# Two heads' scores as 64-row tiles, key norms in the exponential's scale, and a class order for queries and values

### What does this kernel compute?

```python
h = rms_norm(x, norm_g[layer]) * (1.0 + scale) + shift
proj = h @ w_in                       # 1024 -> 3 groups * (q, k, v) * 1024 + z 1024
for g, (window, dilation) in enumerate(((128, 1), (512, 4), (2048, 16))):
    q = rms_norm(qkv[:, :, g, 0], q_norm[g])        # over the 64 of a head
    k = rms_norm(qkv[:, :, g, 1], k_norm[g])
    v = qkv[:, :, g, 2]
    # query t sees the keys t - j*dilation, j = 0 .. window // dilation
    s = (q . k) * 64 ** -0.5 - slope * distance
    o, lse = softmax over the window, and its log denominator
o = sum over g of softmax(lse)[g] * o[g]
x = x + gate * ((o * silu(z)) @ w_out)
```

### What does the change do?

The two heads of a pair are scored together every second item: the keys' and queries' tiles hold head 0 in rows 0 to 63 and head 1 in rows 64 to 127, each score matmul takes 64 rows, and the heads alternate, into banks 4 and 5. Queries have one scaled tile. Keys are copied without a norm; GpSimd squares them, small matmuls with the squares as weights give the sums with keys on the partitions, and the root goes into the exponential as its scale, one exponential for each key block. The key gain is folded into the query's. Queries, the gate, the values' sums and the hidden state of the second layer stand in class order (position mod 4 first), and the views on both sides are changed to match. Projections go round three banks, and bank 3 is for the norms. Weighted values come three items behind the scores instead of two. Transfers of weights are issued from the same GpSimd loop as the key squares.

```diff
-ITEMS = [(kind, 0, r) for r in range(4) for kind in "qkv"]
-ITEMS += [(kind, g, 0) for g in (1, 2) for kind in "qkv"]
+ITEMS = [(kind, 0, r) for r in range(4) for kind in "kqv"]
+ITEMS += [(kind, g, 0) for g in (1, 2) for kind in "kqv"]
 ITEMS += [("z", 0, r) for r in range(4)]
-ITEMS += [(kind, g, r) for r in (1, 2, 3) for g in (1, 2) for kind in "qkv"]
+ITEMS += [(kind, g, r) for r in (1, 2, 3) for g in (1, 2) for kind in "kqv"]
...
-PACKS = []
-for _h in range(2):
-    for _p in range(8):
-        PACKS.append((_h, 0, None, [(kb, 256 if kb < 15 else 128, 256 * (kb % 2)) for kb in (2 * _p, 2 * _p + 1)]))
+PAIRS = []
+for _p in range(8):
+    PAIRS.append((0, None, [(kb, 256 if kb < 15 else 128, 256 * (kb % 2)) for kb in (2 * _p, 2 * _p + 1)]))
 for _r in range(4):
-    for _h in range(2):
-        PACKS.append((_h, 1, _r, [(4 * _r, 256, 0), (4 * _r + 1, 256, 256)]))
-        PACKS.append((_h, 1, _r, [(4 * _r + 2, 256, 0), (4 * _r + 3, 128, 256)]))
-        PACKS.append((_h, 2, _r, [(4 * _r + j, 128, 128 * j) for j in range(4)]))
-NP = len(PACKS)
-NP0 = 16
+    PAIRS.append((1, _r, [(4 * _r, 256, 0), (4 * _r + 1, 256, 256)]))
+    PAIRS.append((1, _r, [(4 * _r + 2, 256, 0), (4 * _r + 3, 128, 256)]))
+    PAIRS.append((2, _r, [(4 * _r + j, 128, 128 * j) for j in range(4)]))
+NPAIR = len(PAIRS)
+NPAIR0 = 8
+NP, NP0 = 2 * NPAIR, 2 * NPAIR0
 NU = 6 * 4
...
+KNORMS = [(0, 3)] + [(g, r) for r in range(4) for g in (1, 2)]
+NK = len(KNORMS)
...
         def norm_sum(t):
             hp, it = divmod(t, NI)
-            n = 24 * hp + QK_BEFORE[it]
+            n = 12 * hp + Q_BEFORE[it]
             e.wait_ge(sem["sq"], n + 1)
-            take(4, "ln_q", n + 1)
-            e.matmul(banks[4][:, :], lhsT=bdones, rhs=sqt[n % 2][:, :], start=True, stop=True).then_inc(sem["nrm_mm"], 1)
-
-        def has_norm(t):
+            take(3, "ln_q", n + 1)
+            e.matmul(banks[3][:, :], lhsT=bdones, rhs=sqt[n % 2][:, :], start=True, stop=True).then_inc(sem["nrm_mm"], 1)
+
+        def key_norms(t):
+
+            hp, it = divmod(t, NI)
+            _, g, r = ITEMS[it]
+            n = NK * hp + KNORMS.index((g, r))
+            e.wait_ge(sem["ksq"], 12 * hp + K_BEFORE[it] + 1)
+            take(3, "ln_k", n + 1)
+            src, nblk = (sqk0, 16) if g == 0 else (sqkr[(n - hp - 1) % 2], 4)
+            for blk in range(nblk):
+                mm = e.matmul(banks[3][:, 2 * blk:2 * blk + 2], lhsT=src[:, 128 * blk:128 * blk + 128],
+                              rhs=bdones[:, 0:128:64], start=True, stop=True)
+            mm.then_inc(sem["kn_mm"], 1)
...
-            b = it % 4
+            b = t % 3
...
-                    if blk == 2 and has_norm(t - 1):
-                        norm_sum(t - 1)
...
+                elif kind == "k":
+                    take(b, "k_kept", 12 * hp + K_BEFORE[it] + 1)
                 else:
-                    take(b, "qk", 24 * hp + QK_BEFORE[it] + 1)
+                    take(b, "q_scaled", 12 * hp + Q_BEFORE[it] + 1)
...
-                    if dc == 5 and has_norm(t - 1):
-                        norm_sum(t - 1)
...
+        def scores(hp, p):
...
+            for h in range(2):
+                take(4 + h, "pexp", NP * hp + 2 * p + h + 1)
+            for i, (kb, ncol, off) in enumerate(jobs):
                 if g == 0:
-                    keys, queries, o = k0, q0[h], kb * 128
+                    keys, queries, o = k0, q0[:, :], kb * 128
                 else:
                     n = (4 * hp + r) % NREG
-                    keys, queries, o = kr[g][:, n, :], qr[g, h][:, n, :], (kb % 4) * 128
-                mm = e.matmul(banks[5][:, off:off + ncol], lhsT=keys[:, o:o + 128], rhs=queries[:, o:o + ncol],
-                              start=True, stop=True)
-            mm.then_inc(sem["s_mm"], 1)
...
-                for kb in range(16):
-                    nb = 2 if kb < 15 else 1
-                    p_ = P0[h][:, kb * 256:kb * 256 + nb * 128].rearrange("p (b q) -> p b q", b=nb)[:, :, 32 * r:32 * r + 32]
-                    e.matmul(bank[:, 32 * kb:32 * (kb + nb)], lhsT=Vt[0][:, kb, 64 * h:64 * h + 128], rhs=p_,
-                             start=(kb == 0), stop=False, skip_group_check=True)
-            for kb, ncol, off in jobs:
-                j = kb % 4
-                out = bank[:, 128 * j:128 * j + ncol] if g == 1 else bank[:, j:512:4]
-                mm = e.matmul(out, lhsT=Vt[g][:, kb, 64 * h:64 * h + 128], rhs=PT[n % 4][:, off:off + ncol],
-                              start=False, stop=False, skip_group_check=True)
-            mm.then_inc(sem["pv_mm"], 1)
...
+        def values(hp, p):
+            g, r, jobs = PAIRS[p]
+            for h in range(2):
+                bank = banks[6 + h]
+                n = NU * hp + 2 * (p - NPAIR0) + h
...
+                    for kb in range(16):
+                        nb = 2 if kb < 15 else 1
+                        p_ = P0[h][:, kb * 256 + 32 * nb * r:kb * 256 + 32 * nb * (r + 1)].rearrange("p (j l) -> p j l", j=4)
+                        e.matmul(bank[:, :].rearrange("p (j i) -> p j i", j=4)[:, :, 8 * kb:8 * (kb + nb)],
+                                 lhsT=Vt[0][:, kb, 64 * h:64 * h + 128], rhs=p_,
+                                 start=(kb == 0), stop=False, skip_group_check=True)
+                for kb, ncol, off in jobs:
+                    j = kb % 4
+                    p_, out = PT[n % 4][:, off:off + ncol], bank[:, 128 * j:128 * j + 128]
+                    if g == 1:
+                        p_ = p_.rearrange("p (j i) -> p j i", j=4)
+                        out = bank[:, :].rearrange("p (j i) -> p j i", j=4)[:, :, 32 * j:32 * j + ncol // 4]
+                    mm = e.matmul(out, lhsT=Vt[g][:, kb, 64 * h:64 * h + 128], rhs=p_,
+                                  start=False, stop=False, skip_group_check=True)
+                mm.then_inc(sem["pv_mm"], 1)
...
-                mm = e.matmul(banks[n % 8][:, :], lhsT=src[:, 512 * (tt // 4) + tt % 4:512 * (tt // 4 + 1):4],
+                mm = e.matmul(banks[n % 8][:, :], lhsT=src[:, 128 * tt:128 * tt + 128],
                               rhs=wo1s[kc][:, half * 512:(half + 1) * 512], start=(kc == 0), stop=(kc == 7))
...
-            if pack_at(t - LAG):
-                scores(*pack_at(t - LAG))
-            at = pack_at(t - LAG - 2)
-            if at and at[1] >= NP0:
+            if is_kind(t - 1, "q"):
+                norm_sum(t - 1)
+            if is_kind(t - 3, "k") and ITEMS[(t - 3) % NI][1:] in KNORMS:
+                key_norms(t - 3)
+            if pair_at(t - LAG):
+                scores(*pair_at(t - LAG))
+            at = pair_at(t - LAG - 3)
+            if at and at[1] >= NPAIR0:
                 values(*at)
...
-            e.activation(out=hT[:, c, tg * 512:(tg + 1) * 512], in_=banks[6 + c % 2][:, :], func=AF.Identity,
+            e.activation(out=hT[:, c, tg * 512:(tg + 1) * 512].rearrange("p (i j) -> p i j", j=4),
+                         in_=banks[6 + c % 2][:, :].rearrange("p (j i) -> p i j", j=4), func=AF.Identity,
                          scale=modA[:, 1, c:c + 1], bias=modT[:, 1, c:c + 1]).then_inc(sem["hT_act"], 1)
...
+        def key_rstd(hp, it):
+
+            _, g, r = ITEMS[it]
+            n = NK * hp + KNORMS.index((g, r))
+            e.wait_ge(sem["kn_mm"], n + 1)
+            nk = 32 if g == 0 else 8
+            dst = rk0[:, :, :] if g == 0 else rkr[g, (4 * hp + r) % NREG]
+            e.activation(out=lnk[:, n % 2, 0:nk], in_=banks[3][:, 0:nk], func=AF.Ln,
+                         scale=1.0 / 64, bias=epsb[:, 0:1]).then_inc(sem["ln_k"], 1)
+            e.wait_ge(sem["ln_k"], n + 1)
+            e.activation(out=dst.rearrange("p b h -> p (b h)"), in_=lnk[:, n % 2, 0:nk], func=AF.Exp,
+                         scale=-0.5).then_inc(sem["rk"], 1)
+
...
+        def exp_scores(hp, p):
+
+            g, r, jobs = PAIRS[p]
+            if p == 0 or p >= NPAIR0:
+                e.wait_ge(sem["rk"], NK * hp + (0 if g == 0 else KNORMS.index((g, r))) + 1)
+            for h in range(2):
+                e.wait_ge(sem["s_mm"], NP * hp + 2 * p + h + 1)
+                if g == 0:
+                    dst = P0[h][:, p * 512:]
+                    if hp > 0 and p == 0:
+                        e.wait_ge(sem["pv_mm"], NU * (hp - 1) + 19 + h)
+                else:
+                    n = NU * hp + 2 * (p - NPAIR0) + h
+                    dst = PT[n % 4]
+                    if n >= 4:
+                        e.wait_ge(sem["pv_mm"], n - 3)
+                for i, (kb, ncol, off) in enumerate(jobs):
+                    rk = rk0[:, kb, h:h + 1] if g == 0 else rkr[g, (4 * hp + r) % NREG][:, kb % 4, h:h + 1]
+                    a = e.activation(out=dst[:, off:off + ncol], in_=banks[4 + h][:, off:off + ncol], func=AF.Exp, scale=rk)
+                    if i == len(jobs) - 1:
+                        a.then_inc(sem["pexp"], 1)
+
+        def denominators(hp, p):
...
+            at = pair_at(t - LAG - 4)
```

(173 more changed lines are left out.)

125 lines of the change are left out of this document (50 added, 75 removed).

### What did one profiled run look like?

How to read it: one execution, slowest core, us unless ns; L and a number is a source line. 1 busy time by engine, 2 the same in 40 slices (tenths; PEclk the granted TensorE clock), 3 DMA queues, 4 the chain that set the end, 5 groups by cost and what they waited for, 6 DMA issues and landing times.

```text
span 1301.9 us, 27537 instructions; the slowest of 8 cores (1289.0 to 1301.9 us)
## 1 busy us (share of the span) xinstructions
PE 1150.7 (88%) x9024; PEld 679.8 (52%) x9024; DVE 812.5 (62%) x1374; ACT 794.9 (61%) x1327; POOL 160.6 (12%) x192
## 2 busy tenths in 40 slices
PE   0389998579978989989989989989989999998898
PEld 0335554234434556556556556556556555655554
DVE  3435666358886647656656656656656765665676
ACT  4132222335465678877877887887887877777710
POOL 3312434010224100000000000000000000000000
PEclk9589999779999999999999999999999999999899
DMA  9926898685203703203113022022221220320524
GB/s 232 200 43 121 174 196 159 147 148 94 33 1 53 111 10 58 46 10 54 33 26 54 11 48 46 18 50 26 38 50 17 43 52 6 56 34 10 147 98 162
DMA packets 73063, 94.80 MB, mean 73 GB/s; under 512 B 37952, under 2 KB 46944, under 8 KB 72928
## 3 DMA queue, kind: packets, MB, share of 16 engines
q0 software_dynamic: 22032, 48.87, 24.3%
q1 hardware_dynamic: 34384, 39.98, 10.4%
q10 hardware_dynamic: 16512, 4.19, 1.5%
HBM read 121.42 MB, written 20.46 MB: 109 GB/s over the span
## 4 chain that ended last, share of the span: by engine, by line
PE 71%; ACT 9%; DMA 8%; issue 7%; DVE 2%; SPq 1%; POOL 1%; ACTq 0%; DVEq 0%; POOLq 0%
PE bank L568 30%; PE bank L449 7%; PE bank L555 6%; PE bank L596 5%; PE bank L534 4%; PE bank L619 4%; PE bank L627 4%; DMA xs<-x 3%; PE bank L499 2%; PE bank L486 2%; PE bank L614 2%; DMA arena<-ada_w 2%; ACT arena L796 2%; ACT arena L786 1%; ACT L817 1%
## 5 line engine op out<-in xcount | busy, mean ns | idle before, releaser
L568 PE MATMUL bank<-hT,arena 128*128 128x512 bf16 x2048 | 505.9, 380 | 0.0
L568 PEld LDWEIGHTS bank<-hT,arena 128*128 128x128 bf16 x2048 | 199.8, 100 | 181.1 <-issue 0.2
L817 ACT ACTIVATE arena<-bank 128x512 bf16<-128x512 f32 (+1 forms) x320 | 179.5, 561 | 32.7 <-PE bank L596 32.5
L786 ACT ACTIVATE arena<-bank,epsb 128x512 f32<-128x512 f32 x192 | 131.9, 687 | 107.7 <-PE bank L534 107.7
L1089 DVE SCALAR_TENSOR_TENSOR arena<-bank,gq,arena 128x512 bf16<-128x512 f32 x96 | 84.7, 882 | 147.9 <-ACT arena L789 147.9
L596 PE MATMUL bank<-arena 128*128 128x256 bf16 (+1 forms) x768 | 119.2, 251 | 20.6 <-ACT arena L817 20.6
L555 PE MATMUL bank<-arena,hT 128*128 128x128 bf16 x2048 | 135.1, 219 | 0.0
L789 ACT ACTIVATE arena<-arena 128x512 f32<-128x512 f32 x192 | 121.2, 631 | 17.6
L555 PEld LDWEIGHTS bank<-arena,hT 128*128 128x128 bf16 x2048 | 125.2, 106 | 8.0
L796 ACT ACTIVATE arena<-bank 128x512 bf16<-128x512 f32 x192 | 112.8, 588 | 19.4 <-PE bank L568 18.0
L1086 DVE SCALAR_TENSOR_TENSOR arena<-bank,vecs_s,arena 128x512 bf16<-128x512 f32 x96 | 84.3, 878 | 64.7 <-ACT arena L789 61.6
(11 more groups left out here) (104 smaller groups left out, 1418.3 us busy)
## 6 DMA issues: line engine op xcount, KB each, us to landing
arena<-w POOLq DMA_DIRECT2D x80, 256.0 KB, 4.9
arena<-ada_w POOLq DMA_DIRECT2D x24, 512.0 KB, 8.5
xs<-x SPq DMA_DIRECT2D x16, 512.0 KB, 18.4
y<-xs SPq DMA_DIRECT2D x16, 512.0 KB, 2.7
arena<-w POOLq DMA_DIRECT2D x8, 512.0 KB, 13.0
conv_in<-arena SPq DMA_DIRECT2D x32, 128.0 KB, 6.7
arena<-conv_in SPq DMA_DIRECT2D x8, 512.0 KB, 6.0
conv_out<-arena SPq DMA_DIRECT2D x32, 128.0 KB, 7.1
```

The source lines that it names most:

```text
L568: mm = e.matmul(banks[b][:, :], lhsT=w[:, dc, :], rhs=hT[:, dc, r * 512:(r + 1) * 512], start=(dc == 0), stop=(dc == 7))
L786: e.activation(out=sdt[n % 2][:, :], in_=banks[4][:, :], func=AF.Ln, scale=1.0 / 64, bias=epsb[:, 0:1]).then_inc(sem["ln_q"], 1)
L817: e.activation(out=dst, in_=banks[5][:, 0:tot], func=AF.Exp).then_inc(sem["pexp"], 1)
```

### How long did it take before?

| | |
|---|---|
| time, median of 3 (lowest to highest) | 1298.94 us (1298.17 to 1299.66) |
| span of the profiled execution, slowest core | 1301.9 us |
| spans of the 8 cores | 1289.0 to 1301.9 us |
| TensorE busy over the span | 1150.7 us, 88% |
| VectorE | 812.5 us, 62% |
| ScalarE | 794.9 us, 61% |
| GpSimd | 160.6 us, 12% |
| chain that ended last, TensorE's share | 71% |

### Did it help?

Change in run time: +3.2%.

| | before | after |
|---|---|---|
| time, median of 5 (lowest to highest) | 1299.17 us (1298.17 to 1301.93) | 1340.06 us (1337.57 to 1447.79) |
| ratio, 95% interval | | 1.0315 (1.0294 to 1.0335) |
| span of the profiled execution | 1301.9 us | 1337.8 us |
| TensorE busy | 88% | 84% |
| ScalarE, VectorE busy | 61%, 62% | 56%, 60% |

The kernel became 3.15% slower, 41 us, where 36 us less had been forecast.

The account below looks back on a forecast made before the run. It took TensorE to bound the attention stage: 5.7 us saved per head pair, 46 in all, off 1298.9, plus 10 for new couplings, gave 1263 us, 8 times in 10 between 1236 and 1298.

Parts of the forecast that it names:

- TensorE bounds the stage: Attention stage, about 440 to 1,245 us: TensorE busy 94.8 of 100 us, so what leaves it counts nearly in full.
- Norm sums: TensorE, per head pair: twelve 512-column norm sums go (2.6 us), 48 key-norm matmuls come (1.4 us), net 1.2 us saved.
- Score tiles of 64 rows: TensorE's scores, 8.3 us per head pair: two heads' neighbouring tiles overlap, 4.1 us saved if fully, counted as 3.1.
- Plain columns for the weighted values of group 2: TensorE: weighted-value matmuls writing every fourth column become plain, 0.39 to 0.22 us per four, 1.4 us saved per head pair.
- ScalarE 10 us less per head pair: ScalarE loses squares and Ln/Exp pairs, gains split exponentials and small key roots: net some 10 us less of 79.
- The split exponentials: ScalarE, attention stage: added work from splitting the exponentials, put at 8 us.
- new couplings: Added time: three projection banks instead of four, bursts of two heads' exponentials, longer end after the last pair; 10 us together.
- The strongest way to the other side: Query banks freed late: 96 queries each stall TensorE 0.6 us, score tiles don't overlap, about 1,330 us; slower had 0.14.

### Why was the prediction wrong?

The main cause of the 41 us: the change leaves the projections three PSUM banks in place of four, while its new order makes the consumers of those banks later. With the norm results written into projection banks that are empty at that moment, and so four banks in the ring again, the same changed kernel took 1246.7 us instead of 1340.1, 4.1% under the kernel before. Per head pair: 106.7 us with three banks, 95.2 with four. Of the 11.5 us, TensorE's recorded waits give 8: 67 us in 640 for the scaling and the gate, 11 per head pair, against 18 us in 600, 3 per head pair, with four banks. The lower clock gives about 3 in the head pair that was read, where two groups of eight projection matmuls took 3.37 and 3.49 us in place of 1.89.

Point by point:

- **TensorE bounds the stage, so what leaves it counts nearly in full.** True before (94.8 of 100 us busy, no projection waiting), and true again with four banks (96.6). In the changed kernel it was 88.1 with no other engine near full; the path ran through the consumers of a bank.
- **Norm sums, 1.2 us saved per head pair.** Right. Sixteen key-norm matmuls went by in 0.43 us (810.62 to 811.05 us with four banks), so 48 cost 1.3 against 2.6 for the twelve wide ones.
- **Score tiles of 64 rows, 3.1 us saved per head pair of at most 4.1.** Wrong, the gain was nothing, though the overlap came. From the end of the projection before to the start of the next group four score matmuls of 256 columns took 0.42 us, as much as in a row, and two of 256 with two of 128 took 0.37. That is half the time per column and a fixed 0.2 us for each group. Twenty such groups in a head pair pay 4.1 us, all that full overlap can give; the prediction had this cost at nothing. Issuing all of one head's scores first left the time at 1245.7 us against 1246.7. The Trainium skill, "TensorEngine Tiling (Array Packing)", Key Properties, says that a change of the tiling mode drains TensorE. The 0.1 us before each score group (783.43 to 783.52) agrees with that, though no run here had the scores without a change of mode.
- **Plain columns for the weighted values of group 2, 1.4 us.** Right. Eight such matmuls took 0.44 us (800.43 to 800.87 us with four banks) where two groups of four took 0.39 each before.
- **ScalarE 10 us less per head pair.** Direction right, size not: 80.0 us before (78.6% of 101.8), 73.9 after (69.3% of 106.7). The split exponentials, one for each key block, cost 12 us more per head pair (206 us over six, against 141 over 6.3), not 8: one of 256 columns took 477 ns, one of 128 took 379.
- **Ten us in all for new couplings.** This is the step that failed. The sum took 10 us for three banks instead of four, bursts of two heads' exponentials and a longer end, without a row for it; giving the fourth bank back was worth 93 us. The rows were there: square 0.59, norm sum 0.38, Ln 0.69, Exp 0.63 and scaling 0.88 us, 3.2 in all, against about 2.5 us for an item, with the norm sum now behind the next projection. The scaling itself rose to 1.12 us, and stayed there (1.12) with GpSimd's squares cut down, so not by contention. In the kernel before the 0.88 is a mean of two kinds: two thirds of the scalings took 0.74 us and one third, as many as there are in group 2, whose inputs alone are read in steps of four positions, some 1.16. In the changed kernel all are read so.
- **The strongest way to the other side.** It had the mechanism: 0.6 us of stall for each of the 96 queries, and nothing from the score tiles, for about 1,330 us (its own terms add up to 1,336 without the 10 us for couplings and 1,346 with them). Measured were 66 stalls of 0.62 us on average for some 72 queries, and no gain from the tiles. It was given as the exception and was the rule. What it lacked was the gate: four gate projections in a row share three banks, and the gates stood behind two heads' exponentials, whose wait for scores and table loads held TensorE for 1.4 and 3.2 us, and a lower clock followed.

That the kernel with four banks, 1246.7 us, lies near the prediction's sum without its couplings, 1298.9 less 46 us of savings or 1253, is luck: of the 46, 25 were the score tiles (3.1 in each of eight head pairs), which gave nothing, and shorter waits of TensorE, which the sum did not have, gave about as much (3.5 us per head pair, worked out below).

How the 93 us divide: with the gates moved ahead of the exponentials alone, still with three banks, the kernel took 1288.5 us (51 less), with the norm sum moved back inside the next projection alone 1310.9 (29 less). Together that would be 80; the runs don't show both at once. Three banks in the order of the kernel before cost only 24 us (1323.6), so it is the pair of fewer banks and later consumers that costs, not either one. The rival, that GpSimd's squares slow VectorE and this holds the banks, fell: with the squares cut down the masks went from 823 and 483 ns to 420, and the time stayed at 1336 and 1342 us in two runs.

What stays open: with four banks a head pair is 6.6 us shorter than in the kernel before. Norms and values give 2.7 of it, recorded waits of TensorE 2 more (30.6 us idle at the norm sums and scores in 600 before, 19.6 in all with four banks). But a recorded wait begins at the modelled end of the matmul before it, some 0.16 us after the next one could have started. Counted from start to start at 0.42 ns a column, TensorE stood still 7.7 us per head pair before and 4.2 with four banks, 3.5 less, which leaves 0.4 us. By the same count it was 14.7 us in the changed kernel. Which part of the new order shortens the waits was not isolated.

### What carries over to other kernels?

Before a buffer is taken out of a ring, add up what each kind of item must go through until its buffer is free, in the order in which each engine's program has it, and compare with the time of the remaining items; do it for every kind of item, the rare ones too (here the gates, four in a row with a table load). An engine's share of busy time says nothing on this: ScalarE stood at 70% and VectorE at 55 to 61% while TensorE waited. A small result that takes a buffer of its own (here norms of 2 to 512 columns) may find room in a buffer of the ring that is empty just then, as it did here. And where an overlap is bought with a switch, count the switches: here 20 times 0.2 us per head pair cancelled all of it. Groups of scores twice as long would, by this estimate from the same figures, save some 2 us per head pair; no run tried it.

### What did the runs show of the hardware?

- A stall of TensorE of 3.17 us, which ended at 886.0, came with a granted clock of 0.70 in the 4 us around its end and 0.87 and 0.98 in the next two windows of 4 us. After another wait of 1.39 us the window from 896 had 0.59. Most of the eight projection matmuls behind each of the two waits came 0.43 us after the one before them, in place of 0.22 (3.37 and 3.49 us for the eight against 1.89): the lower of the two levels, 1.2 GHz in place of 2.4. In four kernels whose longest wait was 0.9 to 1.4 us (both orders of the scores with four banks, the gates first, three banks in the old order) every window of 100 us between 560 and 1160 had 1.00.
- A mask multiply of 512 bf16 columns on VectorE, with both inputs in SBUF, took 823 ns on average where GpSimd's squares ran beside it and 420 without them. The Trainium skill, "SBUF — State Buffer", section SBUF: two separate sides, says that a VectorE operation with two SBUF inputs and a GpSimd operation that reads SBUF take turns on a shared pair of ports, each for a whole instruction. These numbers agree.
- Scaling a 512-column tile on VectorE (one f32 input in PSUM, one in SBUF, bf16 output) took 740 ns with the inputs read in order or in blocks of 32, and 1,125 ns with both read in steps of four positions.
- Score matmuls on 64 rows of 128, two heads in two banks, ran two at a time (0.05 us for 256 columns more, in place of 0.11), but each group of them between 128-row matmuls cost a fixed 0.2 us: four of 256 columns took 0.42 us, no less than on 128 rows.
